# Gated attention between projection slabs: other portion sizes, operands ahead of slab remainders, decay banks swapped, the gated output stored by tiles

## The chip, the cores and the metric

The kernel runs on one core of one Trainium2 chip. The time is device time of one execution in microseconds (us); the shown time of a kernel is the median of its runs. The engines are TensorE (PE, with its weight loads PEld), VectorE (DVE), ScalarE (ACT), GpSimd (POOL) and SyncE (SP); all run their own instruction streams and meet at semaphores.

## What is computed

One inference step of a decoder layer for 1024 prompt tokens and 8 sample tokens (1032 columns), width 1024. The layer has three parallel branches (gated linear attention, mLSTM, S5), then cross-attention and a convolutional FFN. What matters here is the gated linear attention (4 heads of 64 keys and 128 values), with the gating of the mLSTM branch beside it:

```python
a_pre = (ga @ P['w_gla_alpha'][l] + P['b_gla_alpha'][l]).astype(f32)
g = (jax.nn.log_sigmoid(a_pre) / GLA_TAU).reshape(B, T, GLA_HEADS, GLA_DK)
# per chunk of tokens, with state S:
b = jnp.cumsum(gi, axis=2)
diff = b[:, :, :, None, :] - b[:, :, None, :, :]
decay = jnp.exp(jnp.where(mask[:, :, None], diff, -jnp.inf))
att = jnp.einsum('bhid,bhjd,bhijd->bhij', qi, ki, decay)
o = (jnp.einsum('bhij,bhjv->bhiv', att, vi)
     + jnp.einsum('bhid,bhdv->bhiv', qi * jnp.exp(b), S))
y_b = head_rmsnorm(h_b, P['mlstm_head_norm'][l]) * jax.nn.sigmoid(mo.astype(f32))
```

The input projection `hn @ P['w_in'][l]` gives all of q, k, v, gates and merge gates; it is the largest user of PE in the first half of the kernel.

## The kernel before

**Slabs and k-steps.** Every weight matrix is cut into slabs of 128 output columns by 1024 inputs. SP loads slab n into one of two slots of WRAW; ACT rounds it to WH (`act_hi`, L259) and DVE forms the remainder WL = WRAW - WH (`dve_lo`, L264). PE multiplies in three parts (WH with XH at L270, WH with XL at L271, WL with XH at L273); one k-step (128 inputs) is nine matmuls of 344 columns, in three banks of PSUM, and a slab is eight k-steps. A slot of WH and WL is free for slab n+2 when slab n is done.

**Filling.** 40 of the slabs (`FILL_SLAB`) are not computed in one go. The table `FILL` deals their 320 k-steps out in portions, and `pe_fill(point)` puts a portion between two pieces of a branch's own work, so that PE has something to do while DVE and ACT prepare the next piece. At the end of each slab `act_fill` copies the three banks to a staging tile (STAGE, L331, released by `fl_ready`), increments `fl_free`, and rounds the slab after next; `dve_fill` forms its remainder; SP stores the staging tile to DRAM. From the fourth slab on all filled slabs use the same banks 0 to 2 (`fill_bank`), since the branch's own work holds banks 3 to 7. So the first matmul of a slab waits for `fl_free` of the slab before it.

**Gated attention (`pe_gla`, `act_gla`, `dve_gla`).** Two passes (`hp`) over pairs of heads, each with 80 k-steps of filling. A pass transposes the values (L1851), fills portion a, transposes the decayed keys (L1862) and forms the sample states (L1867), fills b and c, forms the chunk states (L1876), fills d, and then goes through eight levels of the decayed score matrix. In level l PE multiplies the level's queries and keys (L1891, 32 small matmuls into banks 3 to 6, `gl_p`) and fills portion l; DVE copies the level's scores into ATT under a mask (L1810, `gl_att`). DVE also makes the operands of level l+1: two differences (L1803, L1804, `gl_d`), then ACT's two exponentials (L1664, L1665, `gl_e`), then two products (L1807, L1808, `gl_qk`). PE's level l+1 waits for `gl_qk` of its operands and `gl_att` of level l. Before, a pass has portions a=6, b=1, c=1, d=8, six k-steps for each level, o=8 and t=8. In a pass DVE ends each level with the remainder of the slab that ended in the portion before (`dve_fill` after the masked copy), and ACT takes the slab's staging copy right after the exponentials of the same level number.

**Ahead of it.** `pe_gla_decay` multiplies WALPHA with GT (L1835, 16 rows) for both passes into accumulator slots 0 (banks 0 to 2) and 1 (banks 3 to 5), does one small product for the head norm (L1190, behind ACT's square L1181, `hn_sq`), waits for both of ACT's copies of the accumulators to AXB (L1629, `gl_x`), and projects the four slabs of the mLSTM's output gate (`pe_project` with SL_MO, G_MO; the first of them uses slot 1). ACT and DVE gate the tiles of MQ one after the other (`gated`, L1555 and L1561, `ml_y`); after the fourth, POOL stores all of MQ to scratch_yb in one DMA (L1569, `yb_stored`). VTOK and ATT lie where MQ lay, so ACT's copy VTOK (L1653) and DVE's clearing of ATT (L1777) wait for that store.

**The mLSTM's start.** `dve_mlstm` clears and fills small tiles (L1403 to L1407) ahead of the first head's KE (L1410), for which PE's L1501 waits.

Of the kernel before, what the change touches and what calls it, by code (L numbers as in the profile page):

```python
# [96 lines left out]
        (("a", 1), ("b", 2), ("c", 5), ("d", 5), ("f", 2), ("g", 1))]  # L97
FILL += [(f"m{h}{p}", k) for h in range(4) for p, k in
         (("a", 1), ("b", 4), ("c", 3), ("d", 3), ("e", 3), ("f", 2))]
FILL += [(f"g{p}{c}", k) for p in range(2) for c, k in  # L100
         (("a", 6), ("b", 1), ("c", 1), ("d", 8), *((str(l), 6) for l in range(LEVELS)), ("o", 8), ("t", 8))]
FILL_AT = {p: i for i, (p, k) in enumerate(FILL)}
FILL_SLAB = [n for first, count in ((SL_ZC, 4), (SL_MQ, 8), (SL_GQ, 8), (SL_Z, 20)) for n in range(first, first + count)]
FILL_SCALE = [1.0] * 4 + [128.0 ** -0.5] * 4 + [1.0] * 4 + [64.0 ** -0.5] * 2 + [1.0] * 26
# [32 lines left out]
def program(nc, I, O):  # L137
    ctx = ExitStack()
    with ctx:
# [48 lines left out]
        def acc(slot):  # L188

            return ps[:, 3 * slot:3 * slot + 3, 0:TG]  # L190

        def t3(ap):

            return ap.rearrange("p (a b) -> p a b", b=TG)
# [1158 lines left out]
        def dve_mlstm(dve, st):  # L1353
# [37 lines left out]
            tt(R8[3][:, :], R8[3][:, :], R8[2][:, :], SU_)  # L1391
            nc.vector.tensor_tensor(R8[4][:, :], li[:, T:N], R8[2][:, :], SU_).then_inc(ml_e, 1)
            dve.wait_ge(ml_e, 1)
            dve_project(dve, SL_MV + 2, 1)
            dve.wait_ge(ml_rows, 8)
            tt(ROWR[96:100, :], ROWS[64:68, 0:T], ROWR[64:68, :].bitcast(F32), SU_)
# [5 lines left out]
            dve_project(dve, SL_MV + 3, 1)  # L1402
            L(nc.vector.memset(V1[:, :, 128:129], 1.0))  # L1403
            L(nc.vector.memset(CC[:, 0, :], 0.0))
            L(nc.vector.memset(KSW[:, :], 0.0))
            L(nc.vector.memset(VSW[:, :], 0.0))
            L(nc.vector.tensor_reduce(FOURTH[:, :], IDENT.rearrange("p (m j) -> p j m", j=4), AX.X, AD))  # L1407
            for h in range(4):
                dve.wait_ge(ml_pe, ml_at("tr", h + 1))
                nc.vector.tensor_tensor(KE[:, :, :], two(5), ECOL[:, :, h:h + 1].to_broadcast([128, 8, 128]),  # L1410
# [154 lines left out]
        mo_act, mo_dve = gated(G_MO, SL_MO, 0, ACT.Sigmoid, MQT)  # L1565

        def pool_store_yb(pool):
            pool.wait_ge(ml_y, 4)
            pool.dma_start(I["yb"], MQT).then_inc(yb_stored, 16)  # L1569

# [51 lines left out]

        def act_gla_decay(act, st):
            act.wait_ge(ml_dve, ml_did("qn", 4))
            for hp in range(2):
                act.wait_ge(gl_a, hp + 1)
                nc.scalar.activation(t3(AX_[:, hp, :]), acc(hp), ACT.Identity, bias=BALPHA[:, hp:hp + 1]).then_inc(gl_x, 1)  # L1629
            act_headnorm_square(act, MQT)  # L1630
            act_headnorm_root(act, 0)
            for hp in range(2):
                act.wait_ge(gl_abs, hp + 1)
                st.link(nc.scalar.activation(LX[:, hp, :], LX[:, hp, :], ACT.Exp, scale=-1.0))
                nc.scalar.activation(LX[:, hp, :], LX[:, hp, :], ACT.Ln, bias=1.0).then_inc(gl_ln, 1)
            for m in range(4):
                mo_act(act, m)

        def act_gla(act, st):
# [9 lines left out]
            for hp in range(2):  # L1649
                act.wait_ge(gl_tr, 2 * hp + 1)  # L1650
                if hp == 0:
                    act.wait_ge(yb_stored, 16)
                nc.scalar.activation(VTOK[:, :, :], four(3), ACT.Copy).then_inc(gl_v, 1)  # L1653
                act_fill(act, f"g{hp}a")
                act.wait_ge(gl_tr, 2 * hp + 2)
                nc.scalar.activation(KD[:, :, :], two(3), ACT.Copy).then_inc(gl_kdt, 1)
                act_fill(act, f"g{hp}b")
                act_fill(act, f"g{hp}c")
                act_fill(act, f"g{hp}d")
                for l in range(1, LEVELS):  # L1660
                    act.wait_ge(gl_d, (LEVELS - 1) * hp + l)
                    q_, k_ = (QT[:, :], KTL[:, :]) if l % 2 else (TMP[:, 0, 0:T], TMP[:, 1, 0:T])
                    q_, k_ = halves(q_, l), halves(k_, l)
                    nc.scalar.activation(q_[:, :, 1, :], q_[:, :, 1, :], ACT.Exp).then_inc(gl_e, 1)  # L1664
                    nc.scalar.activation(k_[:, :, 0, :], k_[:, :, 0, :], ACT.Exp).then_inc(gl_e, 1)  # L1665
                    act_fill(act, f"g{hp}{l - 1}")
                act.wait_ge(gl_p, LEVELS * hp + LEVELS)
                nc.scalar.activation(QT[:, :], GB[:, hp, 0:T], ACT.Exp).then_inc(gl_qe, 1)
                act_fill(act, f"g{hp}{LEVELS - 1}")

                act.wait_ge(gl_o, hp + 1)
                nc.scalar.activation(ATT[:, :, :], four(3), ACT.Square).then_inc(gl_osq, 1)
                act.wait_ge(gl_ms, hp + 1)
                nc.scalar.activation(GMS[:, :], GMS[:, :], ACT.Sqrt, bias=EPSC, scale=1.0 / 128).then_inc(gl_rt, 1)
                act_fill(act, f"g{hp}o")
                act.wait_ge(gl_ot, hp + 1)
                for h2 in range(2):
                    nc.scalar.activation(GVT[:, 2 * hp + h2, 0:T].rearrange("p (c i) -> p c i", i=128),
                                         two(3 + 2 * h2), ACT.Copy, scale=GLAN[:, 2 * hp + h2:2 * hp + h2 + 1]).then_inc(gl_oo, 1)
                act.wait_ge(gl_os, hp + 1)  # L1680
                nc.scalar.activation(GVT[:, 2 * hp:2 * hp + 2, T:N], ps[:, 7, 384:400].rearrange("p (b h) -> p h b", h=2),
                                     ACT.Copy).then_inc(gl_oso, 1)
                if hp == 0:
                    start(1)
                else:
                    act.wait_ge(gl_oso, 2)
                    act_headnorm_square(act, GVT)
                act_fill(act, f"g{hp}t")
# [26 lines left out]
        def dve_gla(dve, st):  # L1715
# [38 lines left out]
            for hp in range(2):  # L1754
# [18 lines left out]
                dve.wait_ge(gl_kv, hp + 1)  # L1773
                nc.vector.tensor_tensor(GS[:, :, :], GS[:, :, :], two(5), AD).then_inc(gl_sn, 1)
                if hp == 0:
                    dve.wait_ge(yb_stored, 16)
                L(nc.vector.memset(ATT[:, :, :], 0.0))  # L1777
                dve_fill(dve, f"g{hp}c")
                dve.wait_ge(gl_sn, hp + 1)
# [2 lines left out]
                for c in range(NCH):  # L1782
                    for h2 in range(2):
# [5 lines left out]
                        if h2:  # L1789
                            ins.then_inc(gl_sz, 1)  # L1790
                            dve.wait_ge(gl_sz, 8 * hp + c + 1)
                dve_fill(dve, f"g{hp}d")
                for l in range(LEVELS):
                    n = LEVELS * hp + l
                    if l + 1 < LEVELS:
# [10 lines left out]
                        qq, kk = halves(GQT[:, hp, 0:T], l + 1), halves(GKT[:, hp, 0:T], l + 1)  # L1806
                        nc.vector.tensor_tensor(q_[:, :, 1, :], q_[:, :, 1, :], qq[:, :, 1, :], M).then_inc(gl_qk, 1)  # L1807
                        nc.vector.tensor_tensor(k_[:, :, 0, :], k_[:, :, 0, :], kk[:, :, 0, :], M).then_inc(gl_qk, 1)  # L1808
                    dve.wait_ge(gl_p, n + 1)
                    nc.vector.copy_predicated(ATT[:, :, :], LVL[:, l, :].unsqueeze(1).to_broadcast([128, 16, 128]),  # L1810
                                              four(3)).then_inc(gl_att, 1)
                    dve.wait_ge(gl_att, n + 1)
                    if l + 1 < LEVELS:
                        dve_fill(dve, f"g{hp}{l}")
                dve.wait_ge(gl_qe, hp + 1)
                nc.vector.tensor_tensor(QT[:, :], QT[:, :], GQT[:, hp, 0:T], M).then_inc(gl_qe2, 1)
                dve_fill(dve, f"g{hp}{LEVELS - 1}")
# [11 lines left out]
        def pe_gla_decay(pe):  # L1829
            pe.wait_ge(fl_free, 20)  # L1830
            pe.wait_ge(ml_on, 4)
            pe.wait_ge(consts_in, 32)
            for hp in range(2):
                for t in range(NTG):
                    last = pe.matmul(banks(hp)[t], WALPHA[:, hp * 128:hp * 128 + 128], GT[0:16, t * TG:(t + 1) * TG],  # L1835
                                     start=True, stop=True)
                last.then_inc(gl_a, 1)
            pe_headnorm(pe, 0)
            pe.wait_ge(gl_x, 2)
            pe_project(pe, SL_MO, G_MO, 4)  # L1840

        def pe_gla(pe):
            pe.wait_ge(acc_free[1], (G_MO + 4) // 2)
# [1128 lines left out]
```

## Time and profile before

| | before |
|---|---|
| median of 3 runs | 2257.79 us (2255.55 to 2263.89) |
| the profiled execution, its time | 2255.92 us |
| the profiled execution, its span | 2253.9 us |
| PE busy | 2186.2 us, 97% of the span |
| DVE, ACT, POOL busy | 1155.6, 605.5, 283.3 us |
| mean granted clock of PE | 0.992 |
| gated attention on PE, both passes | 622.7 to 934.9 us |

PE's idle time is what other engines can still cost; the other engines' idle time costs nothing by itself. The view of waits says what PE waited for, and the view of windows gives the granted clock of a stretch (1.00 is 2.4 GHz, 0.50 is 1.2 GHz).

### The profile page before, as it was taken

To read this page: it belongs to the slowest core of one execution; us is meant where nothing else is said; L and a number is where in the kernel's file an instruction comes from. 1 tells how busy PE (TensorE), PEld (TensorE's weight loads), DVE (VectorE), ACT (ScalarE), POOL (GpSimd) and SP (SyncE) were. 2 spreads that over 40 slices of the span, in tenths; PEclk is the share of its full clock that TensorE was granted. 3 is DMA by queue.
4 is the path that set the end of the run, shared out by engine and by line. 5 is a ranking of instruction groups with operands and counts; after the bars stand their busy time and mean duration, and the time that the engine had idled before them with its cause. 6 is when DMAs were issued, how large, how long until landed. Compare 5 with 4: busy or idle time off the path is not lost.

```text
span 2253.9 us, 34099 instructions
## 1 busy us (share of the span) xinstructions
PE 2186.2 (97%) x14582; PEld 2139.1 (95%) x14582; DVE 1155.6 (51%) x1334; ACT 605.5 (27%) x765; POOL 283.3 (13%) x439
## 2 busy tenths in 40 slices
PE   6899999999999999999999999999999999999997
PEld 6899999999989999999999988999999999999997
DVE  6613656345454354235644234446656655656657
ACT  5313334333322322333322034221111111111113
POOL 6886920000000000000000000000000000000001
PEclk9999999999999999999999999999999999999998
DMA  7312115122331222235412143111111111111112
GB/s 264 112 66 73 67 55 179 49 86 77 133 116 66 85 78 84 105 141 178 141 47 82 41 174 153 47 49 48 47 47 47 47 47 47 47 47 47 47 47 80
DMA packets 50366, 191.36 MB, mean 85 GB/s; under 512 B 5824, under 2 KB 11264, under 8 KB 46768
## 3 DMA queue, kind: packets, MB, share of 16 engines
q1 hardware_dynamic: 37472, 119.39, 15.4%
q0 software_dynamic: 10752, 52.74, 6.2%
q10 hardware_dynamic: 2016, 17.35, 2.0%
q8 instruction: 104, 1.70, 0.3%
q14 instruction: 22, 0.18, 0.0%
HBM read 152.53 MB, written 35.93 MB: 84 GB/s over the span
## 4 chain that ended last, share of the span: by engine, by line
PE 89%; DVE 4%; issue 3%; ACT 2%; DMA 2%; POOL 0%; DVEq 0%; ACTq 0%; POOLq 0%
PE ps L270 26%; PE ps L271 25%; PE ps L273 25%; PE ps L1891 1%; PE ps L2235 1%; PE ps L2211 1%; DMA WRAW<-in_wslabs 1%; DVE WL L264 1%; ACT STAGE L331 1%; PE ps L2245 1%; DVE TMP L630 1%; ACT WH L259 1%; DVE XL L447 0%; DVE XR L2685 0%; DMA scratch_yb<-MQ 0%
## 5 line engine op out<-in xcount | busy, mean ns | idle before, releaser
L270 PE MATMUL ps<-XH,WH 128*128 128x344 f32 x1752 | 565.1, 325 | 20.9 <-ACT STAGE L331 12.5
L271 PE MATMUL ps<-XL,WH 128*128 128x344 f32 x1560 | 495.5, 321 | 0.0
L270 PE MATMUL ps<-XN,WH 128*128 128x344 f32 x1248 | 398.6, 321 | 0.2 <-DVE WL L264 0.2
L271 PE MATMUL ps<-XN,WH 128*128 128x344 f32 x1248 | 397.0, 321 | 0.0
L273 PE MATMUL ps<-XH,WL 128*128 128x344 f32 x1752 | 371.8, 320 | 0.0
L264 DVE TENSOR_TENSOR WL<-WRAW,WH 128x1024 fp32r<-128x1024 f32 x177 | 219.8, 1242 | 281.5 <-ACT WH L259 280.9
L270 PEld LDWEIGHTS ps<-XH,WH 128*128 128x128 f32 x1752 | 330.6, 189 | 32.6 <-issue 24.8
L259 ACT ACTIVATE WH<-WRAW 128x1024 fp32r<-128x1024 f32 x177 | 186.6, 1054 | 529.2 <-PE ps L273 509.6
L271 PEld LDWEIGHTS ps<-XL,WH 128*128 128x128 f32 x1560 | 294.8, 189 | 0.1
L273 PEld LDWEIGHTS ps<-XH,WL 128*128 128x128 f32 x1752 | 293.9, 188 | 0.0
L273 PE MATMUL ps<-XN,WL 128*128 128x344 f32 x1248 | 264.1, 319 | 0.0
L270 PEld LDWEIGHTS ps<-XN,WH 128*128 128x128 f32 x1248 | 234.7, 188 | 1.1 <-issue 0.9
L271 PEld LDWEIGHTS ps<-XN,WH 128*128 128x128 f32 x1248 | 234.5, 188 | 0.5 <-issue 0.5
L273 PEld LDWEIGHTS ps<-XN,WL 128*128 128x128 f32 x1248 | 209.2, 188 | 0.0
L270 PE MATMUL ps<-HH,WH 128*128 128x344 f32 x480 | 151.9, 319 | 0.0
L271 PE MATMUL ps<-HL,WH 128*128 128x344 f32 x480 | 151.8, 320 | 0.0
L2631 DVE TENSOR_TENSOR UB<-ps,RB 128x1032 f32<-128x1032 f32 x44 | 54.2, 1232 | 174.2 <-PE ps L273 168.4
L2649 DVE TENSOR_TENSOR XR<-XR,ps 128x1032 f32<-128x1032 f32 x80 | 98.2, 1227 | 34.5 <-PE ps L273 34.5
L331 ACT ACTIVATE STAGE<-ps 128x1032 f32<-128x1032 f32 x40 | 41.2, 1031 | 269.7 <-PE ps L273 269.7
L273 PE MATMUL ps<-HH,WL 128*128 128x344 f32 x480 | 101.7, 320 | 0.0
L2438 POOL DMA_DIRECT2D out_up_state<-UPS x1 | 0.6, 584 | 719.1 <-DVE UPS L2613 719.1
L270 PEld LDWEIGHTS ps<-HH,WH 128*128 128x128 f32 x480 | 90.3, 188 | 0.0
(541 smaller groups left out, 3130.5 us busy)
## 6 DMA issues: line engine op xcount, KB each, us to landing
WRAW<-in_wslabs SPq DMA_DIRECT2D x177, 512.0 KB, 3.4
scratch_spill<-STAGE SPq DMA_DIRECT2D x40, 516.0 KB, 2.7
ZS<-scratch_spill POOLq DMA_DIRECT2D x24, 516.0 KB, 5.6
XIN<-in_xT POOLq DMA_DIRECT2D x1, 4128.0 KB, 17.2
XR<-in_xT ACTq DMA_DIRECT2D x2, 2064.0 KB, 7.9
out_y<-XR SPq DMA_DIRECT2D x12, 344.0 KB, 2.5
CACHES<-in_ck ACTq DMA_DIRECT2D x4, 1024.0 KB, 13.7
CACHES<-in_cv ACTq DMA_DIRECT2D x4, 1024.0 KB, 16.1
```

What stands on the lines that cost most here:

```text
L259: nc.scalar.activation(WH[:, slot], WRAW[:, slot], ACT.Copy).then_inc(w_hi, 1)
L264: nc.vector.tensor_tensor(WL[:, slot], WRAW[:, slot], WH[:, slot].bitcast(F32), ALU.subtract).then_inc(w_lo, 1)
L270: pe.matmul(out[t], WH[:, slot, w, :], xh(k, t), start=(k == 0), stop=False)
L271: pe.matmul(out[t], WH[:, slot, w, :], xl(k, t), start=False, stop=False)
L273: last = pe.matmul(out[t], WL[:, slot, w, :], xh(k, t), start=False, stop=(k == nk - 1))
L331: nc.scalar.activation(t3(staged(g)), acc(fill_bank(g)), ACT.Copy, scale=FILL_SCALE[g]).then_inc(fl_free, 1)
L630: nc.vector.scalar_tensor_tensor(out=TMP[:, kt % 2, :], in0=XIN[:, kt, :], scalar=GAIN[:, 0, kt:kt + 1], in1=RB[:, :], op0=ALU.mult, op1=A ...
L1891: last = pe.matmul(two(3 + 2 * h2)[:, c, :], k_[pr, chunk(c)], q_[pr, chunk(c)], start=True, stop=True)
L2211: last = pe.matmul(score_bank(t, h), QX[:, 2 * h + dh, t * 128:t * 128 + 128], MK2[:, 2 * h + dh, :], start=(dh == 0), stop=(dh == 1))
L2235: last = pe.matmul(two(out_bank(t))[:, 2 * h + dv, :], MV2[:, mh, c:c + 128], PT[t % 2][:, h, mh, :], start=(mh == 0), stop=(mh == 1))
L2631: nc.vector.tensor_tensor(t3(UB[:, k % 2, 2:N + 2]), acc((g + k) % 2), t3(RB[:, :]), M).then_inc(acc_free[(g + k) % 2], 1)
L2649: nc.vector.tensor_tensor(t3(x), t3(x), acc(gg % 2), AD).then_inc(acc_free[gg % 2], 1)
```

## The change

- The portions of the two passes differ now, and nearly all have four or eight k-steps. First pass: a=8, b=4, c=4, d=8, levels 4 4 4 4 8 4 4 8, o=8, t=8. Second pass: a=6, b=1, c=1, d=8, levels 4 4 8 8 4 4 8 8, o=8, t=8. The sum stays at 80 a pass. A slab ends only where a portion ends.
- In a level, DVE takes the slab remainder after the products of the next level and ahead of the masked copy; ACT takes the staging copy of portion l-2 (for level 1, that of d) behind the exponentials of level l.
- The decay products of the first pass go to slot 1 and those of the second to slot 0. ACT squares for the head norm ahead of its copies to AXB. PE starts the first output-gate slab after the first of these copies, and the other three after the second.
- POOL stores MQ in four DMAs, each behind the gate of its tile; whoever waited for 16 at `yb_stored` waits for 64.
- In the mLSTM, DVE clears KSW and VSW and forms FOURTH three slabs earlier in its stream, ahead of the remainder of the third value slab.

```diff
+FILL += [(f"g{p}{c}", k) for p, (start, levels) in enumerate((((8, 4, 4), (4, 4, 4, 4, 8, 4, 4, 8)),
+                                                              ((6, 1, 1), (4, 4, 8, 8, 4, 4, 8, 8)))) for c, k in
+         (*zip("abc", start), ("d", 8), *((str(l), k) for l, k in enumerate(levels)), ("o", 8), ("t", 8))]
...
         def pool_store_yb(pool):
-            pool.wait_ge(ml_y, 4)
-            pool.dma_start(I["yb"], MQT).then_inc(yb_stored, 16)
+            for m in range(4):
+                pool.wait_ge(ml_y, m + 1)
+                pool.dma_start(I["yb"][:, m, :], MQT[:, m, :]).then_inc(yb_stored, 16)
...
             act.wait_ge(ml_dve, ml_did("qn", 4))
+            act_headnorm_square(act, MQT)
             for hp in range(2):
                 act.wait_ge(gl_a, hp + 1)
-                nc.scalar.activation(t3(AX_[:, hp, :]), acc(hp), ACT.Identity, bias=BALPHA[:, hp:hp + 1]).then_inc(gl_x, 1)
-            act_headnorm_square(act, MQT)
+                nc.scalar.activation(t3(AX_[:, hp, :]), acc(1 - hp), ACT.Identity, bias=BALPHA[:, hp:hp + 1]).then_inc(gl_x, 1)
...
-                act_fill(act, f"g{hp}d")
                 for l in range(1, LEVELS):
...
-                    act_fill(act, f"g{hp}{l - 1}")
+                    act_fill(act, f"g{hp}{l - 2}" if l >= 2 else f"g{hp}d")
+                act_fill(act, f"g{hp}{LEVELS - 2}")
...
-                dve_fill(dve, f"g{hp}d")
                 for l in range(LEVELS):
...
+                    dve_fill(dve, f"g{hp}{l - 1}" if l else f"g{hp}d")
                     dve.wait_ge(gl_p, n + 1)
...
-                    if l + 1 < LEVELS:
-                        dve_fill(dve, f"g{hp}{l}")
...
             pe_headnorm(pe, 0)
+            assert G_MO % 2 == 1
+            pe.wait_ge(gl_x, 1)
+            pe_project(pe, SL_MO, G_MO, 1)
             pe.wait_ge(gl_x, 2)
-            pe_project(pe, SL_MO, G_MO, 4)
+            pe_project(pe, SL_MO + 1, G_MO + 1, 3)
```

DVE in the first pass, from the end of the chunk states (SZ) to the second masked copy. WL is a slab's remainder, QT and KTL (odd levels) or TMP (even levels) are the operands. Before:

```order
L264 TENSOR_TENSOR WL<-WRAW,WH 128x1024 [waits w_hi,gl_sz]
L1803 TENSOR_TENSOR QT<-GB 128x512
L1804 TENSOR_TENSOR KTL<-GB 128x512 [waits dve_step]
L1807 TENSOR_TENSOR QT<-QT,GQ 128x512 [waits gl_e]
L1808 TENSOR_TENSOR KTL<-KTL,GK 128x512
L1810 COPY_PREDICATED ATT<-LVL,ps 128x2048 [waits gl_p]
L1803 TENSOR_TENSOR TMP<-GB 128x256x2 [waits gl_att]
L1804 TENSOR_TENSOR TMP<-GB 128x256x2 [waits dve_step]
L1807 TENSOR_TENSOR TMP<-TMP,GQ 128x256x2 [waits gl_e]
L1808 TENSOR_TENSOR TMP<-TMP,GK 128x256x2
L1810 COPY_PREDICATED ATT<-LVL,ps 128x2048 [waits gl_p]
```

And now:

```order
L1804 TENSOR_TENSOR QT<-GB 128x512 [waits gl_sz]
L1805 TENSOR_TENSOR KTL<-GB 128x512 [waits dve_step]
L1808 TENSOR_TENSOR QT<-QT,GQ 128x512 [waits gl_e]
L1809 TENSOR_TENSOR KTL<-KTL,GK 128x512
L265 TENSOR_TENSOR WL<-WRAW,WH 128x1024 [waits w_hi]
L1812 COPY_PREDICATED ATT<-LVL,ps 128x2048 [waits gl_p]
L1804 TENSOR_TENSOR TMP<-GB 128x256x2 [waits gl_att]
L1805 TENSOR_TENSOR TMP<-GB 128x256x2 [waits dve_step]
L1808 TENSOR_TENSOR TMP<-TMP,GQ 128x256x2 [waits gl_e]
L1809 TENSOR_TENSOR TMP<-TMP,GK 128x256x2
L1812 COPY_PREDICATED ATT<-LVL,ps 128x2048 [waits gl_p]
```

The remainder of the slab that ended in portion d has moved behind the operands of level 1.

ACT at the same place, from the staging copy of c's slab on (the pairs on QT, KTL and TMP are the exponentials). Before:

```order
L331 ACTIVATE STAGE_54<-ps 128x1032 [waits fl_stored,fl_ready]
L259 ACTIVATE WH<-WRAW 128x1024 [waits w_loaded0]
L1664 ACTIVATE QT<-QT 128x512 [waits gl_d]
L1665 ACTIVATE KTL<-KTL 128x512
L1664 ACTIVATE TMP<-TMP 128x256x2 [waits gl_d]
L1665 ACTIVATE TMP<-TMP 128x256x2
L331 ACTIVATE STAGE_54<-ps 128x1032 [waits fl_stored,fl_ready]
L259 ACTIVATE WH<-WRAW 128x1024 [waits w_loaded1]
L1664 ACTIVATE QT<-QT 128x128x4 [waits gl_d]
L1665 ACTIVATE KTL<-KTL 128x128x4
```

And now:

```order
L1665 ACTIVATE QT<-QT 128x512 [waits gl_d]
L1666 ACTIVATE KTL<-KTL 128x512
L332 ACTIVATE STAGE_54<-ps 128x1032 [waits fl_stored,fl_ready]
L260 ACTIVATE WH<-WRAW 128x1024 [waits w_loaded1]
L1665 ACTIVATE TMP<-TMP 128x256x2 [waits gl_d]
L1666 ACTIVATE TMP<-TMP 128x256x2
L1665 ACTIVATE QT<-QT 128x128x4 [waits gl_d]
L1666 ACTIVATE KTL<-KTL 128x128x4
L332 ACTIVATE STAGE_54<-ps 128x1032 [waits fl_stored,fl_ready]
L260 ACTIVATE WH<-WRAW 128x1024 [waits w_loaded0]
```

The first staging copy shown of now (the slab that ends with portion d) stands behind the exponentials of level 1, and the next one (the slab that ends with portion 1) behind those of level 3.

ACT at the end of the mLSTM, around the copies to AXB; the row on TMP is the head norm's square, the row on RB its root. Before:

```order
L1341 ACTIVATE RS_127<-ps 128x8 [waits ml_pe]
L1629 ACTIVATE AXB<-ps,SC 128x1032 [waits gl_a,ml_dve]
L1629 ACTIVATE AXB<-ps,SC 128x1032 [waits gl_a]
L1181 ACTIVATE TMP<-MQ 128x32
L1186 ACTIVATE RB<-ps,SC 128x32 [waits hn_sum]
```

And now:

```order
L260 ACTIVATE WH<-WRAW 128x1024 [waits w_loaded0]
L1342 ACTIVATE RS_127<-ps 128x8 [waits ml_pe]
L1182 ACTIVATE TMP<-MQ 128x32 [waits ml_dve]
L1632 ACTIVATE AXB<-ps,SC 128x1032 [waits gl_a] x2
L1187 ACTIVATE RB<-ps,SC 128x32 [waits hn_sum]
```

The square has moved ahead of both copies.

## Rows read from the trace of the kernel before

**Rows 1.** The page: its span, and each engine's busy time, share, instructions.

```profile
span 2253.9 us, 34099 instructions
PE 2186.2 (97%) x14582; PEld 2139.1 (95%) x14582; DVE 1155.6 (51%) x1334; ACT 605.5 (27%) x765; POOL 283.3 (13%) x439
```

**Rows 2.** Waits of PE, whole span: waiting line, releaser, us in total, times, longest.

```profile
PE ps L270 <- ACT STAGE L331: 12.5, 13, 1.2
...
PE ps L1862 <- ACT VTOK L1653: 2.3, 1, 2.3
...
PE ps L1501 <- DVE KE L1410: 1.7, 1, 1.7
...
PE ps L1190 <- ACT TMP L1181: 1.3, 1, 1.3
```

**Rows 3.** The same view for 575 to 940 us.

```profile
PE ps L270 <- ACT STAGE L331: 9.7, 8, 1.2
```

**Rows 4.** The chain that ended last: start, us, what; score products of both passes.

```profile
655.60 1.99 PE ps L1891 x32
666.27 1.99 PE ps L1891 x32
...
736.19 1.98 PE ps L1891 x32
...
810.45 1.99 PE ps L1891 x32
...
891.04 1.99 PE ps L1891 x32
```

**Rows 5.** Timeline, 686 to 694 us: start, us, engine, line, what [idle before, releaser].

```profile
686.30 1.03 ACT L331 ACTIVATE STAGE<-ps 128x1032 f32<-128x1032 f32 x1 [9.16 <-PE ps L273]
...
688.39 1.23 DVE L264 TENSOR_TENSOR WL<-WRAW,WH 128x1024 fp32r<-128x1024 f32 x1 [5.46 <-ACT WH L259]
...
689.53 0.68 DVE L1803 TENSOR_TENSOR TMP<-GB 128x512 f32<-128x512 f32 x1
...
692.15 0.69 DVE L1807 TENSOR_TENSOR TMP<-TMP,GQ 128x512 f32<-128x512 f32 x1 [1.22 <-ACT TMP L1665]
...
693.37 2.48 DVE L1810 COPY_PREDICATED ATT<-LVL,ps 128x2048 f32<-128x2048 uint8 x1
```

**Rows 6.** Timeline of PE, VTOK's reader and what follows; of ACT, VTOK itself.

```profile
635.63 1.09 PE L1862 MATMUL ps<-CF,QT 128*128 128x128 f32 x8 [2.35 <-ACT VTOK L1653]
...
633.71 1.88 ACT L1653 ACTIVATE VTOK<-ps 128x2048 f32<-128x2048 f32 x1 [4.87 <-DMA scratch_yb<-MQ]
```

**Rows 7.** DMA issues: what, queue, count, KB each, median us to landing.

```profile
scratch_yb<-MQ POOLq DMA_DIRECT2D x1, 2064.0 KB, 8.1
...
out_c_s<-CS POOLq DMA_DIRECT2D x4, 512.0 KB, 2.9
```

**Rows 8.** Timeline, 569 to 576 us: decay products, copies, square, first gate matmul.

```profile
569.38 3.96 PE L1835 MATMUL ps<-GT,WALPHA 16*128 16x344 f32 x12
...
571.47 1.12 ACT L1629 ACTIVATE AXB<-ps,SC 128x1032 f32<-128x1032 f32 x1 [1.81 <-PE ps L1835]
...
574.39 0.22 ACT L1181 ACTIVATE TMP<-MQ 128x32 f32<-128x32 f32 x1
...
575.11 0.63 PE L270 MATMUL ps<-XH,WH 128*128 128x344 f32 x1
```

**Rows 9.** Windows: stretch, length, busy time of PE, PEld, DVE, ACT, POOL; granted clock, DMA.

```profile
569.30:572.70 3.40, 3.40 (x14) 2.20 (x13) 1.67 (x4) 1.48 (x3) 0.80 (x2) 1.00 0.64 212
572.70:579.50 6.80, 5.47 (x19) 4.84 (x18) 3.38 (x7) 5.34 (x7) 2.44 (x4) 0.50 0.94 347
```

**Rows 10.** Timeline of DVE at the mLSTM's third value slab and first head.

```profile
400.73 1.22 DVE L264 TENSOR_TENSOR WL<-WRAW,WH 128x1024 fp32r<-128x1024 f32 x1 [7.37 <-ACT WH L259]
...
415.45 0.17 DVE L1405 MEMSET KSW<- 128x128 f32 x1
...
416.32 1.22 DVE L1410 TENSOR_TENSOR KE<-ps,ECOL 128x1024 f32<-128x1024 f32 x1
```

More of the change, by code:

```diff
@@ L99 @@
          (("a", 1), ("b", 4), ("c", 3), ("d", 3), ("e", 3), ("f", 2))]
-FILL += [(f"g{p}{c}", k) for p in range(2) for c, k in
-         (("a", 6), ("b", 1), ("c", 1), ("d", 8), *((str(l), 6) for l in range(LEVELS)), ("o", 8), ("t", 8))]
+FILL += [(f"g{p}{c}", k) for p, (start, levels) in enumerate((((8, 4, 4), (4, 4, 4, 4, 8, 4, 4, 8)),
+                                                              ((6, 1, 1), (4, 4, 8, 8, 4, 4, 8, 8)))) for c, k in
+         (*zip("abc", start), ("d", 8), *((str(l), k) for l, k in enumerate(levels)), ("o", 8), ("t", 8))]
 FILL_AT = {p: i for i, (p, k) in enumerate(FILL)}
@@ L1393, in dve_mlstm @@
             dve.wait_ge(ml_e, 1)
+            L(nc.vector.memset(KSW[:, :], 0.0))
+            L(nc.vector.memset(VSW[:, :], 0.0))
+            L(nc.vector.tensor_reduce(FOURTH[:, :], IDENT.rearrange("p (m j) -> p j m", j=4), AX.X, AD))
             dve_project(dve, SL_MV + 2, 1)
@@ L1404, in dve_mlstm @@
             L(nc.vector.memset(CC[:, 0, :], 0.0))
-            L(nc.vector.memset(KSW[:, :], 0.0))
-            L(nc.vector.memset(VSW[:, :], 0.0))
-            L(nc.vector.tensor_reduce(FOURTH[:, :], IDENT.rearrange("p (m j) -> p j m", j=4), AX.X, AD))
             for h in range(4):
@@ L1651, in act_gla @@
                 if hp == 0:
-                    act.wait_ge(yb_stored, 16)
+                    act.wait_ge(yb_stored, 64)
                 nc.scalar.activation(VTOK[:, :, :], four(3), ACT.Copy).then_inc(gl_v, 1)
@@ L1775, in dve_gla @@
                 if hp == 0:
-                    dve.wait_ge(yb_stored, 16)
+                    dve.wait_ge(yb_stored, 64)
                 L(nc.vector.memset(ATT[:, :, :], 0.0))
@@ L1834, in pe_gla_decay @@
                 for t in range(NTG):
-                    last = pe.matmul(banks(hp)[t], WALPHA[:, hp * 128:hp * 128 + 128], GT[0:16, t * TG:(t + 1) * TG],
+                    last = pe.matmul(banks(1 - hp)[t], WALPHA[:, hp * 128:hp * 128 + 128], GT[0:16, t * TG:(t + 1) * TG],
                                      start=True, stop=True)
```

## The prediction

> **What bounds the kernel now.** I began with the page: PE is busy for 2186.2 of 2253.9 us [rows 1], so no other engine bounds the kernel, and a change that leaves PE's work alone can win only what PE waits. The view of waits puts names to that [rows 2]; the four rows there are those that the change touches. The largest is a matmul of a fill waiting for ACT's staging copy: 13 times, 12.5 us, and 8 of them, 9.7 us, fall in the gated attention [rows 3]. They are slab ends in the middle of a portion: the next slab uses the same banks, so PE stands until the copy is out. The other three are single waits: 2.3 us for VTOK, 1.7 for KE, 1.3 for the head norm's square. The chain that ended last shows the price of a slab end better than the wait does [rows 4]. Between the first two score products lie 10.67 us (655.60 to 666.27): six k-steps without a wait and the 1.99 us of the score product. All seven intervals of a pass take 736.19 - 655.60 = 80.59 us, where seven of 10.67 would be 74.69. So the four broken portions of a pass cost 5.90 us, 1.48 each: the wait, and the emptying and refilling of PE around it. The second pass has the same, 891.04 - 810.45 = 80.59.
>
> **The portions.** Each slab now ends with a portion, and behind it comes a piece of the branch's own work. Inside the levels that is a score product of 1.99 us. The staging copy takes 1.03 us [rows 5] and starts about 0.1 us behind the slab's last matmul, so it is out after 1.1 us, and 0.85 us are left. If ACT is free at that moment, all eight broken portions go: 2 x 5.90 = **11.8 us**. The matmuls stay the same in number, and no portion is added or dropped.
>
> Whether ACT is free, and whether DVE keeps up with the shorter portions, has to be walked through. A k-step is (10.67 - 1.99) / 6 = 1.447 us, so a level with four takes 1.99 + 5.79 = 7.78 us on PE, against 10.67 before. From rows 5, DVE and ACT need: from the staging copy's start to the remainder's start 2.09 us (688.39 - 686.30), for the remainder 1.14 us until the next instruction starts, for the masked copy 2.5, from the first difference of the next operands to the end of both exponentials 2.62 (692.15 - 689.53), and to the end of the products 3.84 (693.37 - 689.53). Count from a slab end, where a score product starts, into two four-step portions:
> - remainder 2.2 to 3.3; masked copy 3.3 to 5.85; operands of the level after next 5.85 to 9.7, in the new order.
> - PE: score product to 1.99, four k-steps to 7.78. The next score product needs the masked copy (5.85) and has 1.9 us to spare; it ends at 9.77.
> - second masked copy 9.9 to 12.4; differences and exponentials to 15.0; PE's slab ends at 9.77 + 5.79 = 15.56. ACT is done with the exponentials 0.5 us before, and copies at once.
>
> So one pair takes 15.56 us on PE and 1.14 + 2 x (2.5 + 3.84) = 13.8 us on DVE: DVE keeps up, but with little left. The narrowest place is the staging copy behind the exponentials: 0.5 us, and 0.85 us behind it, 1.35 in all. An eight-step portion adds 5.79 us of room. What stands behind the moved staging copy on ACT is the rounding of the slab after next, and on SP the store and the next load; PE needs that slab a whole slab (eight k-steps, 11.6 us) later. All of that is idle-time work now, and I cost it at nothing; if it were late, it would show as waits for WL.
>
> **The values and the store.** PE waited 2.35 us for VTOK, which ended at 633.71 + 1.88 = 635.6 [rows 6]; ACT had waited 4.87 us for the store of MQ. Two edits each remove this alone. Portion a grows from six to eight k-steps, 2.9 us, so that PE gets there at 635.63 - 2.35 + 2.9 = 636.2, later than VTOK. And the last of four stores is a quarter of 2064 KB: the nearest row, 512 KB from the same queue, lands after 2.9 us against 8.1 [rows 7], so VTOK starts up to 5 us sooner. Portions b and c grow too (four k-steps each against one), and the levels of this pass have eight fewer: the sum of a pass stays. Gain **2.4 us**, and no more, since both cover the same wait. The three earlier stores are issued while PE works on slabs of 11 us; POOL has nothing queued behind them but the load of GS, which used to come after the one large store anyway.
>
> **The head.** The decay products run from 569.38 for 3.96 us. The square came at 574.39 because it stood behind both copies to AXB; now it stands ahead of them and behind nothing that is late, so PE's 1.33 us of waiting for it go [rows 2, 8]. Behind it PE would wait for `gl_x`: the first copy (571.47, 1.12 us) moves back by the square's 0.22 us to about 572.8, and frees just the banks of the first output-gate slab, so no wait takes its place. Gain 1.3 us at the same clock.
>
> The clock is the open term here. It was granted at 1.00 while the decay products ran, with PE busy for all of 569.30 to 572.70, and at 0.50 (1.2 GHz) from 572.70 to 579.50 [rows 9]. It fell before the wait began (569.38 + 3.96 = 573.3). So I take it that the fall stays. If the low stretch ends at the same time, 1.3 us more of PE's work lies in it, at half speed, and 0.65 of the gain is lost again: 0.65 is one bound. If it does not come at all, the 4.4 us from 575.11 to 579.50 run at full speed and save 2.2 us more: 3.5 is the other. I take **1.3**, nearer the lower end, by the row that shows the fall ahead of the wait. The Trainium skill, page "TensorE: Matmul & The Clock Gate", section "Part 1: The HAM clock gate", says that the slow clock is what PE has by default and that activity releases it. By that rule a PE without the wait would keep the full clock or get it back sooner, and the head would give up to 3.5 us. Here the trace does not agree: PE was busy for the whole stretch ahead of the fall [rows 9].
>
> **KE.** Five small operations stood ahead of KE; three move away, and KE starts where KSW's clearing started, at 415.45 instead of 416.32 [rows 10]. PE waits 1.7 us there, so it waits 0.87 less: **0.9 us**. They go to where DVE stood for 7.37 us; their 0.87 us are hidden by that, and would cost 0.87 if that wait were not there.
>
> Writing the output-gate projection as one slab and three gives PE more instructions in its program, none more to execute except a loop's start; I cost it at nothing, and up to 0.3 us.
>
> **Sum.** 11.8 + 2.4 + 1.3 + 0.9 = 16.4 us. Against the profiled execution's own time of 2255.92 that gives 2239.5. The median of the runs is 2257.79, 1.9 us above it, which gives 2241.4; I take the middle, **2240.5 us**, 0.75% faster. From here to the end PE follows the same chain, and everything behind 935 us moves along with it.
>
> **Rivals.**
> - *The clock stays up* (chance 0.12): 2.2 us more than the forecast, 2238.3. The rule cited above is for it, the order of events in rows 8 and 9 against it.
> - *The slab ends wait on* (0.08): the staging copies stand behind the exponentials, and if DVE's chain is more than 1.35 us later than I walked it, PE waits at them as before. Without the 11.8 us, 4.6 remain: 2252.3, within 0.5%. Against it: every duration of the walk is from this trace.
> - *The gain is given back later* (0.05): something behind 935 us comes at its own time, not at PE's, and PE meets it sooner. Then up to 16.4 us come back, 2257. Against it: the waits of PE in rows 2 are on engines that follow PE, not on transfers.
> - *DVE becomes the bound of the four-step portions* (0.04), the one that ends slower. There are ten of them (six in the first pass, four in the second). If the masked copy or the operands take longer among the other work, PE waits at each; it is even at 1.64 us each. A wait as long as the one in rows 2 and 8, with a low stretch beside it as in rows 9, costs 1.33 + 2.2 = 3.5 us; ten of them take 35 from the forecast's gain of 16.4, and the time is 2240.5 + 35 = 2275.5. For it: 13.8 of 15.56 us of DVE is close. Against it: PE waited 2.35 us at VTOK [rows 6] without any lasting loss.
>
> **How the numbers follow.** My forecast has 0.71. About 0.5% of the time, 11.3 us, is what a measurement of this kernel tells from no change; the forecast and the first rival lie beyond it (0.83 faster), the second and third within it (0.13), the fourth on the other side (0.04). The range reaches from the first rival, with the refill around the single waits gained as well, 2236, to the forecast on the median's base with half of the slab ends still waiting, 2241.4 + 5.9, rounded up to 2248.
>
> **What would show it.** In the profile after: no waits for STAGE in the gated attention; score products of the first pass 7 x 1.99 + 32 x 1.447 = 60.2 us from first to last, of the second 13.9 + 40 x 1.447 = 71.8; no wait for VTOK; the square ahead of the copies and the first gate matmul about 0.45 us behind the decay products; a wait for KE of about 0.8 us. Waits of L1891's successor for ATT, or for STAGE behind exponentials, would make it wrong, and so would new waits behind 935 us.

## The result, and the profile after

The changed kernel takes 2249.23 us (median of 9 runs, 2242.86 to 2251.04) against 2263.89 us (9 runs, 2255.55 to 2271.03) for the kernel before in the same comparison: ratio 0.9942, 95% interval 0.9927 to 0.9957. It is 0.58% faster, as forecast in sign. The difference is 14.7 us, where 16.4 were forecast. The time is 8.7 us above the forecast 2240.5 and 1.2 us above the upper end of its range, 2248. The profiled execution took 2248.31 us.

The page of the changed kernel, its span and its busy times, beside [rows 1]:

```profile
span 2246.5 us, 34093 instructions
PE 2192.4 (98%) x14582; PEld 2146.3 (96%) x14582; DVE 1155.4 (51%) x1334; ACT 605.2 (27%) x765; POOL 283.9 (13%) x442
```

PE's waits over the whole span, the rows that answer to [rows 2] (waiting line, releaser, us in total, times, longest):

```profile
PE ps L271 <- ACT STAGE L332: 2.8, 5, 0.6
...
PE ps L1502 <- DVE KE L1411: 0.8, 1, 0.8
```

STAGE fell from 12.5 us to 2.8, KE from 1.7 to 0.8, and the rows for VTOK and for the square are gone. The same view for 560 to 940 us, where [rows 3] had 9.7 us, has no row at all.

The chain that ended last, the score products of both passes, beside [rows 4]:

```profile
668.82 1.99 PE ps L1894 x32
676.66 1.99 PE ps L1894 x32
...
700.22 1.99 PE ps L1894 x32
713.73 1.99 PE ps L1894 x32
...
729.43 1.99 PE ps L1894 x32
...
806.52 1.99 PE ps L1894 x32
...
878.44 1.99 PE ps L1894 x32
```

A level with four k-steps takes 7.84 us, one with eight 13.51. First to last: 60.61 us in the first pass and 71.92 in the second, where the forecast had 60.2 and 71.8.

The head, timeline of the changed kernel beside [rows 8] (start, us, engine, line, what, idle time before and its releaser), and its granted clock beside [rows 9] (length; busy time of PE, PEld, DVE, ACT, POOL; clock; DMA):

```profile
572.88 6.09 PE L1835 MATMUL ps<-GT,WALPHA 16*128 16x344 f32 x12
...
574.86 0.23 ACT L1182 ACTIVATE TMP<-MQ 128x32 f32<-128x32 f32 x1 [1.70 <-DVE MQ L1469]
...
575.57 1.12 ACT L1632 ACTIVATE AXB<-ps,SC 128x1032 f32<-128x1032 f32 x1 [0.48 <-PE ps L1835]
...
578.90 0.64 PE L1191 MATMUL ps<-TMP,CF 128*128 128x32 f32 x2
...
579.35 0.63 PE L271 MATMUL ps<-XH,WH 128*128 128x344 f32 x1
```

```profile
574.30:584.40 10.10, 10.10 (x29) 7.71 (x28) 3.83 (x11) 6.68 (x8) 3.25 (x5) 0.50 0.83 301
```

The square is ahead of the copies, and the first gate matmul starts 0.38 us behind the end of the decay products (572.88 + 6.09 = 578.97), about as said. But the decay products took 6.09 us in place of 3.96: at 574.1 us, with four of the twelve started and PE busy throughout, the clock fell to 0.50 (1.2 GHz), and it came back only 10.2 us later, at 584.3.

### The profile page after: what moved, and what is told of

Read it like the earlier page. It is cut to its first block, busy times and chain, and to the rows that moved or that the text cites. A ratio compares the mean times of both kernels' runs of the same rounds, so it can differ in the third digit from the quotient of the medians.

```text
span 2246.5 us, 34093 instructions
## 1 busy us (share of the span) xinstructions
PE 2192.4 (98%) x14582; PEld 2146.3 (96%) x14582; DVE 1155.4 (51%) x1334; ACT 605.2 (27%) x765; POOL 283.9 (13%) x442
## 3 DMA queue, kind: packets, MB, share of 16 engines
q1 hardware_dynamic: 37472, 119.39, 15.5%
## 4 chain that ended last, share of the span: by engine, by line
PE 93%; DVE 4%; ACT 1%; DMA 1%; issue 0%; POOL 0%; DVEq 0%; ACTq 0%; POOLq 0%
PE ps L271 27%; PE ps L272 26%; PE ps L274 26%; PE ps L1894 1%; PE ps L2238 1%; PE ps L2214 1%; DMA WRAW<-in_wslabs 1%; DVE WL L265 1%; PE ps L2248 1%; DVE TMP L631 0%; DVE XR L2688 0%; ACT WH L260 0%; DVE XL L448 0%; PE ps L2227 0%; PE ps L1079 0%
## 6 DMA issues: line engine op xcount, KB each, us to landing
XIN<-in_xT POOLq DMA_DIRECT2D x1, 4128.0 KB, 17.6
```

## The experiments

In none of these kernels is a part of the computation left out.

**The two kernels again.** No edit.

> The kernel before, unchanged, for a second profile and more times. Theory A (the forecast's base was off, its terms were not): the low-clock stretches of PE fall differently from execution to execution, so this profile shows them at other places or in another total than the first (five stretches, 34.8 us in all), its time lies in 2255 to 2271, the median near 2264, and the STAGE, VTOK and KE waits are again 12.5, 2.3 and 1.7 us within 0.3. Rival B (the low stretches belong to the kernel, and the change added some): the same five stretches, 34.8 us within 3.4.

> The changed kernel, unchanged, for a second profile and more times. Theory A: 2243 to 2251 again; no PE wait in the gated attention, score products 60.6 and 71.9 us from first to last; low-clock stretches at other places than the first profile's (21, 76, 107, 342, 404, 574, 1301, 2237 us), so that the stretch from the decay products to the second head norm product, 352.3 us in the first profile, moves by up to 2 us with them. Rival B: the same eight stretches within 3.4 us of their total, 55 us.

Measured side by side: the kernel before 2258.17 us (12 runs) and, as the reference, 2265.32 (17 runs), 7 us apart for one and the same program, so the first is not near the 2264 that theory A named; the changed kernel 2248.23 (6 runs, 2243.86 to 2252.17; ratio 0.9932, 0.9910 to 0.9955). Over all comparisons of this study the kernel before has 74 runs, from 2255.51 to 2271.35, median 2262.57; the changed kernel has 15, from 2242.86 to 2252.17, median 2248.78. The view of spans and mean granted clocks, in the order before, before again, after, after again:

```profile
core 0: 2253.9 us, clock 0.992
```
```profile
core 0: 2266.9 us, clock 0.987
```
```profile
core 0: 2246.5 us, clock 0.989
```
```profile
core 0: 2246.7 us, clock 0.988
```

The waits of the second profile of before are those of the first:

```profile
PE ps L270 <- ACT STAGE L331: 12.5, 13, 1.2
...
PE ps L1862 <- ACT VTOK L1653: 2.4, 1, 2.4
...
PE ps L1501 <- DVE KE L1410: 1.7, 1, 1.7
```

So the 13.0 us between two executions of the same program do not come from the waits that the change touches; 7.5 of them lie ahead of the first decay product. The first profile has five low-clock stretches, 35.9 us within the span (the expectation had 34.8), the second has nine, 58.1 us. Four of the five come back near the same places (20, 75, 573 to 577 us and the end), the one at 337 us does not, and five are new. Span times clock is what the span would be at full clock if all of it went at PE's pace, that is, with the low stretches counted at half their length: 2253.9 - 18.0 = 2235.9 and 2266.9 - 29.0 = 2237.9 us. The difference is nearly all clock. At the decay products one stretch lasts 6.8 us in [rows 9], and in the second profile twice that:

```profile
577.50:591.00 13.50, 12.17 (x32) 8.98 (x32) 4.72 (x12) 7.55 (x9) 3.25 (x5) 0.50 0.90 337
```

The Trainium skill, page "TensorE: Matmul & The Clock Gate", section "Part 1: The HAM clock gate", says that the number of matmuls that run at the slow clock at a kernel's start varies from run to run of one kernel. Here the low clock of the whole kernel varies too, 36 us against 58. Theory A stands on its main point, the waits. The places speak for both: the second profile of the changed kernel has seven stretches, five of them near places of the first one's eight. Rival B has one thing more for it: both profiles of the changed kernel have 51 to 53 us of low clock, neither as little as 36. The rest came as theory A said: no PE wait from 560 to 940 us, and score products of 60.6 and 71.9 us from first to last.

For the changed kernel the spans with the low stretches at half are 2221.0 and 2220.4. Against 2235.9 and 2237.9 the change is worth 16.2 us at equal clock. The times of all runs, each multiplied by its own clock, say nearly the same: 2238.6 as the mean of 65 runs of before (those whose clock is listed), 2223.0 of 15 runs of after, 15.7 us apart.

**The new order with the old portions.** The table of before, the rest as in the changed kernel:

```diff
-... (((8, 4, 4), (4, 4, 4, 4, 8, 4, 4, 8)), ((6, 1, 1), (4, 4, 8, 8, 4, 4, 8, 8))) ...
+... (((6, 1, 1), (6, 6, 6, 6, 6, 6, 6, 6)), ((6, 1, 1), (6, 6, 6, 6, 6, 6, 6, 6))) ...
```

> The changed kernel with the portions of the kernel before (6, 1, 1 and six in every level), in the new order. Theory A: slabs end inside portions again, four in each pass, so the waits for STAGE are back: 9.7 us or more in the gated attention, score products at least 80.6 us from first to last in each pass. Two of the four come two k-steps into a portion (1.99 + 2 x 1.45 = 4.9 us behind the score product's start), where ACT still has the exponentials ahead of the copy (they end at about 7.1 us), so these may be 2.2 us longer than in the kernel before, and a pass 85.0. Time 11.8 to 21 us above the changed kernel, 2260 to 2269. Rival B (the order carries the gain): score products 74.7 us (seven of 10.67) and no STAGE waits, time level with the changed kernel.

2271.93 us (10 runs; before beside it 2262.75; ratio 1.0040, 1.0026 to 1.0054): 23 above the changed kernel, slower than before. PE's waits from 575 to 940 us, and ACT's timeline at the first slab that ends two k-steps into a portion:

```profile
PE ps L271 <- ACT STAGE L332: 17.6, 8, 3.2
```
```profile
674.77 0.63 ACT L1665 ACTIVATE QT<-QT 128x512 f32<-128x512 f32 x1 [8.18 <-DVE KTL L1805]
675.30 0.61 ACT L1666 ACTIVATE KTL<-KTL 128x512 f32<-128x512 f32 x1
675.82 1.01 ACT L332 ACTIVATE STAGE<-ps 128x1032 f32<-128x1032 f32 x1
```
```profile
676.98 0.62 PE L271 MATMUL ps<-XH,WH 128*128 128x344 f32 x1 [3.19 <-ACT STAGE L332]
```

The copy stands behind two exponentials that come late, and PE waits 3.19 us in place of 1.2. Eight waits of 4 x 3.2 and 4 x 1.2 make the 17.6. From the first to the last score product a pass takes 86.0 us (forecast 85.0). Theory A held in its mechanism, and the order alone loses; the time lies 3 us above theory A's 2260 to 2269, and beside two of the four long waits stands a low-clock stretch of 3.4 us, which theory A had not counted.

**The new portions with the old order.** The first lines are ACT's; in DVE's the remainder moves from ahead of the masked copy to behind it.

```diff
+                act_fill(act, f"g{hp}d")
                 for l in range(1, LEVELS):
...
-                    act_fill(act, f"g{hp}{l - 2}" if l >= 2 else f"g{hp}d")
-                act_fill(act, f"g{hp}{LEVELS - 2}")
+                    act_fill(act, f"g{hp}{l - 1}")
...
-                    dve_fill(dve, f"g{hp}{l - 1}" if l else f"g{hp}d")
+                    if l + 1 < LEVELS:
+                        dve_fill(dve, f"g{hp}{l}")
```

> The changed kernel with its portions of four and eight, but with the order of the kernel before in the levels: DVE's remainder behind the masked copy, ACT's staging copy of portion l-1 behind the exponentials of level l. Theory A (the portions carry the 11.8 us, the order is there to fit them): a slab still ends only where a portion ends, so there is no wait for STAGE in the gated attention; the staging copy now stands ahead of the next exponentials and delays them by up to 1.1 us in four-step levels, which the 1.9 us to spare take. Score products 60.6 and 71.9 us from first to last within 1 us each; time level with the changed kernel within 2 us. Rival B (the order carries it): waits for ATT or for the operands of up to 1.1 us at the ten four-step levels, score products 5 us or more longer in each pass, time up to 10 us above the changed kernel.

2258.97 us (10 runs, ratio to before 0.9990, 0.9976 to 1.0003): no better than before, and 10.2 above the changed kernel, about as rival B said. The score products take 68.0 and 75.9 us from first to last, 7.4 and 4.0 longer than in the changed kernel; rival B had 5 or more for each. The wait for STAGE is gone from the gated attention, and another has taken its place. PE's waits from 575 to 940 us, then DVE's timeline over one such level, then PE's score product:

```profile
PE ps L1896 <- DVE ATT L1812: 9.5, 5, 2.0
```
```profile
670.13 1.23 DVE L265 TENSOR_TENSOR WL<-WRAW,WH 128x1024 fp32r<-128x1024 f32 x1 [7.42 <-ACT WH L260]
671.27 0.68 DVE L1805 TENSOR_TENSOR QT<-GB 128x512 f32<-128x512 f32 x1
...
674.57 0.69 DVE L1810 TENSOR_TENSOR KTL<-KTL,GK 128x512 f32<-128x512 f32 x1
675.28 2.43 DVE L1812 COPY_PREDICATED ATT<-LVL,ps 128x2048 f32<-128x2048 uint8 x1
```
```profile
677.85 3.05 PE L1896 MATMUL ps<-QT,KTL 64*128 64x128 f32 x32 [2.00 <-DVE ATT L1812]
```

The price is near rival B's, the mechanism neither theory's: it is not ACT's copy that delays the exponentials, it is the remainder. It waits for ACT's rounding and holds up the differences (671.27), and with them products, masked copy and the next score product. DVE had sat idle for 7.42 us just before. Theory A had left the remainder out. In the changed kernel the same slab end looks like this (DVE, then ACT at the pair's second slab end):

```profile
666.87 0.69 DVE L1809 TENSOR_TENSOR KTL<-KTL,GK 128x512 f32<-128x512 f32 x1
670.87 1.22 DVE L265 TENSOR_TENSOR WL<-WRAW,WH 128x1024 fp32r<-128x1024 f32 x1 [3.31 <-ACT WH L260]
672.12 2.50 DVE L1812 COPY_PREDICATED ATT<-LVL,ps 128x2048 f32<-128x2048 uint8 x1
...
678.69 2.49 DVE L1812 COPY_PREDICATED ATT<-LVL,ps 128x2048 f32<-128x2048 uint8 x1
```
```profile
683.21 0.62 ACT L1666 ACTIVATE KTL<-KTL 128x512 f32<-128x512 f32 x1
684.56 1.03 ACT L332 ACTIVATE STAGE<-ps 128x1032 f32<-128x1032 f32 x1 [0.73 <-PE ps L274]
```

The operands are done (666.87) before the remainder comes, and ACT has been idle for 0.73 us when the slab ends and the staging copy starts (the walk ahead had 0.5). Portions and order are one edit: each alone loses nearly all of it or more.

**The wait for VTOK, with neither, one or the other of its two edits.** The first kernel has both of these diffs, the second only the one on the portions, the third only the one on the store:

```diff
-... (((8, 4, 4), (4, 4, 4, 4, 8, 4, 4, 8)), ...
+... (((6, 1, 1), (4, 4, 8, 8, 4, 4, 8, 8)), ...
...
-            for m in range(4):
-                pool.wait_ge(ml_y, m + 1)
-                pool.dma_start(I["yb"][:, m, :], MQT[:, m, :]).then_inc(yb_stored, 16)
+            pool.wait_ge(ml_y, 4)
+            pool.dma_start(I["yb"], MQT).then_inc(yb_stored, 16)
```

> The changed kernel without either of the two edits at the values: MQ is stored in one DMA behind its last tile, and the first pass has the portions of the second (a=6, b=1, c=1, levels 4 4 8 8 4 4 8 8). Theory: PE's wait for VTOK is back at 2.3 to 2.4 us, and ACT waits some 4.9 us for the store. Rival (the new order or head already took the wait away): no wait, or under 0.5 us.

> The store in four tiles alone: first pass with a=6, b=1, c=1 and levels 4 4 8 8 4 4 8 8. The forecast said that the store alone removes the wait: VTOK starts up to 5 us sooner, PE's wait of 2.35 us is gone. Rival: the last quarter queues behind the earlier three and lands late; each microsecond less gained above 2.6 leaves that much of the wait.

> The larger portion a alone: MQ in one DMA, portions of the changed kernel (a=8). The forecast said that two k-steps more, 2.9 us, cover the wait of 2.35 us: no wait for VTOK, while ACT still waits some 4.9 us for the store. Rival: the wait moves with the longer DMA or portion b comes too soon for the keys, and 0.5 us or more of waiting stays at the transposes of keys or at the sample states.

With neither edit the wait is back, PE's only one from 560 to 940 us. Then PE's row at the same product with the larger portion alone, and the DMA issue with the four stores alone:

```profile
PE ps L1864 <- ACT VTOK L1654: 2.4, 1, 2.4
```
```profile
640.59 1.03 PE L1864 MATMUL ps<-CF,QT 128*128 128x128 f32 x8
```
```profile
scratch_yb<-MQ POOLq DMA_DIRECT2D x4, 516.0 KB, 3.3
```

Either edit alone clears it: from the first gate matmul to the second head norm product both kernels take 345.8 to 345.9 us, the one with neither 348.6, 2.7 more. Each of the three is one profiled execution; the three times, 2248.6 to 2249.4, are too close to tell apart, so this rests on the traces. With the larger portion alone ACT still waits 4.87 us for the store, and PE comes later; with the four stores alone ACT does not wait for the store at all. A quarter landed after 3.3 us (median of the four), near the row of 2.9 that the forecast took [rows 7].

**The head of before in the changed kernel, and 128 rows.** The first kernel undoes the head's edit (banks, square, waits). The second has the new head and pads WALPHA with zeros; the third has the old head and the padding; the fourth is the kernel before with the padding alone:

```diff
-        WALPHA = cst("WALPHA", [16, 256])
+        WALPHA = cst("WALPHA", [128, 256])
...
-... GT[0:16, t * TG:(t + 1) * TG],
+... GT[:, t * TG:(t + 1) * TG],
...
-    a["walpha"] = f["w_gla_alpha"][0]
+    a["walpha"] = np.concatenate([f["w_gla_alpha"][0], z((112, 256), np.float32)], 0)
```

> The changed kernel with the head of the kernel before: decay products in their old banks, the square behind both copies, one wait and one projection of four slabs. If the head's edit gives what the forecast said (1.3 us at the same clock), this is 1.3 us slower than the changed kernel, at the edge of what the times tell, and PE waits 1.3 us for the square again. If the edit made the low-clock stretch at the decay products longer (10.2 us in the changed kernel's profile, 6.8 in that of before), this kernel shows 6.8 again and is level with the changed kernel or up to 1 us faster.

> The changed kernel with the decay products over 128 rows in place of 16: WALPHA is padded with 112 rows of zeros, so the result and the number of products and their columns stay. If the clock falls at the decay products because they use few rows, there is no low stretch there, the products take 12 x 0.29 = 3.5 us in place of 6.09, and the kernel is up to 5.1 us faster than the changed kernel (10.24 us at half speed), about 2244. If the fall comes from what lies ahead of them (small products and waits at the end of the mLSTM), the low stretch stays within 3.4 us and the time is the changed kernel's within 0.1%.

> The changed kernel with 128-row decay products and the head of the kernel before (old banks, square behind both copies, one wait, one projection of four). With no low clock at the head, the head's edit shows by itself: the forecast gave it 1.3 us at the same clock, so from the first decay product to the first gate matmul this takes 5.0 to 5.2 us against 3.70 in the kernel with 128 rows and the new head. Where PE then waits for the square with nothing to do, the clock may fall there; in that case the head costs up to 2.2 us more. In the other case the time is 1.3 us above that kernel's 2241.6, at the edge of what the times tell.

> The kernel before with one edit: WALPHA padded with 112 rows of zeros, so that the decay products run over 128 rows in place of 16 (same result, same number of products). If the 16-row products make the clock fall, the low stretch at 570 us (6.8 and 13.7 us in two profiles of the kernel before) is gone, and the median falls by 3.4 to 6.8 us from the 2262 to 2265 of the kernel before, with less spread between executions. If the fall has another cause and the first run with 128 rows was luck, the low stretch is there and the time is level.

The old head takes 2247.73 us, level with the changed kernel's 2248.23 beside it; PE waits 1.3 us for the square again, and the low stretch is 10.2 us long as well. By times alone the head's edit is worth nothing that can be told. With 128 rows there is no fall. The changed kernel with the new head, then with the old one, then the clock of the former around the products:

```profile
576.88 3.72 PE L1835 MATMUL ps<-GT,WALPHA 128*128 128x344 f32 x12
...
580.58 0.40 PE L271 MATMUL ps<-XH,WH 128*128 128x344 f32 x1
```
```profile
571.49 3.72 PE L1835 MATMUL ps<-GT,WALPHA 128*128 128x344 f32 x12
...
576.53 0.41 PE L1191 MATMUL ps<-TMP,CF 128*128 128x32 f32 x2 [1.33 <-ACT TMP L1182]
...
576.85 0.42 PE L271 MATMUL ps<-XH,WH 128*128 128x344 f32 x1
```
```profile
576.90:580.40 3.50, 3.50 (x14) 2.35 (x14) 1.78 (x5) 1.58 (x4) 0.92 (x2) 1.00 0.62 226
580.60:583.60 3.00, 3.00 (x22) 3.00 (x21) 2.68 (x5) 2.93 (x4) 2.13 (x4) 1.00 0.83 248
```

At full clock the head takes 580.58 - 576.88 = 3.70 us, with the old edit 576.85 - 571.49 = 5.36: the edit is worth 1.66 there, the wait of 1.33 and the refill (expected 5.0 to 5.2 and 3.70).

With the new head and 128 rows the kernel takes 2241.64 us (6 runs; ratio to before 0.9906, 0.9884 to 0.9929), the fastest of this study; with the old head 2244.16 (4 runs). Since the kernel before with 128 rows showed no gain (2263.58 against 2262.75), the fastest one was run again:

> The changed kernel with 128-row decay products again, unchanged, for more times and a second profile. If the 6 us against the changed kernel are the missing low-clock stretch at the decay products, the median is again 2241 to 2243, no low stretch lies between 560 and 940 us in the profile, and the first gate matmul comes 3.7 us behind the first decay product. If the first set of times was a lucky one, the median is 2246 or more, and a low stretch stands somewhere in 560 to 940 us, as in the kernel before with 128 rows, where it stood behind the wait for VTOK.

2245.24 us (6 runs, ratio 0.9925, 0.9903 to 0.9946), between the two expectations. Its profile again has no low stretch from 560 to 940 us and the gate matmul 3.7 us behind the first decay product. The twelve runs together have the median 2242.4 (2239.10 to 2247.80), against 2248.8 for the 15 of the changed kernel, and all twelve lie below that; the means are 4.9 us apart. By the ratios to before alone the second set (0.9925) is not told apart from the changed kernel (0.9942 and 0.9932). Multiplied by their clocks the twelve runs give 2223.2 us, the 15 of the changed kernel 2223.0: what the padding gains is clock (mean 0.9909 against 0.9887). In the kernel before the padding did its work at the head (clock 1.00), but in that profile the clock fell later, behind the wait for VTOK (PE's row, then the clock):

```profile
642.07 1.09 PE L1862 MATMUL ps<-CF,QT 128*128 128x128 f32 x8 [2.36 <-ACT VTOK L1653]
```
```profile
643.90:647.30 3.40, 3.40 (x12) 2.67 (x11) 2.11 (x2) 0.32 (x1) 0.53 (x1) 0.54 0.03 5
```

That is one stretch of 3.4 us, 1.7 us of time. The ten runs have a mean clock of 0.9900, hardly more than the 0.9896 of before. Why the median shows no gain at all is open; its interval (0.9976 to 1.0007) leaves room for up to 5 us.

## Why the prediction was wrong, step by step

- *The portions (11.8 us) and VTOK (2.4 us): right.* From the first gate matmul to the second head norm product PE took 345.8 us in the changed kernel's profile and 359.8 in before's. A fair difference needs the clock out: with 128 rows there is no low stretch in it and it is 343.6, and before with 128 rows has 359.4 with the one stretch of 3.4 us, 357.7 without its 1.7. The difference is 14.1 us; forecast 14.2. That the order was needed for it, and that either of VTOK's two edits suffices, the runs with one part showed.
- *KE (0.9 us): right*, 1.7 to 0.8.
- *The head (1.3 us): right in its mechanism, 1.66 at full clock*, and not visible with 16 rows: from the first decay product to the first gate matmul the two profiles of before took 5.7 and 8.7 us, those of the changed kernel 6.5 and 7.1. That the clock's fall stays was right as well; it did so in all ten profiles with 16-row products. But its length was taken from one profile (6.8 us), and it is 6.8, 10.2 or 13.7.
- *The sum (16.4 us) was nearly right, and what it was taken from was wrong.* At equal clock the change is worth 15.7 us (16.2 by the profiles). From the first decay product to the second head norm product, where all terms but KE lie, the profiles of before took 365.6 and 368.9 us, those of the changed kernel 352.3 both times; with the low stretches counted at half, 362.1 twice and 347.2 twice. That is 14.9 us; forecast 15.5. The step that failed reads "against the profiled execution's own time of 2255.92 ... I take the middle": 2240.5 + 16.4 = 2256.9 was the base. Of 74 runs of before, only five are as fast as 2255.92 or faster, and eleven as 2257.79; the median is 2262.57, 5.7 us above the base. A sign of it was in the table, the granted clock of 0.992, though only more runs could show how high that is: no run among the 65 with a listed clock has a higher one, and by their clocks they fall into 18 at 0.987 to 0.988 (median 2265.9), 25 at 0.989 to 0.990 (2262.7) and 22 at 0.991 to 0.992 (2258.3).
- *The rest.* All runs of the changed kernel have the median 2248.8, 8.3 us above the forecast: 5.7 of base, 0.7 of the sum, and 1.9 of clock, since the changed kernel's runs have a mean clock of 0.9887 and before's 0.9896. Whether the change itself brings that lower clock, or the 15 runs are a small sample, is not settled.
- *The rivals.* The clock did not stay up. No slab end waited on. Nothing was given back behind the gated attention: from the second head norm product to the end it is 1321.4 and 1318.7 us in two profiles of the changed kernel, 1319.0 and 1321.2 in two of before. DVE did not become the bound: the staging copy, the narrowest place, had 0.73 us to spare. The run with the old order shows that DVE holds PE up once a remainder stands ahead of the operands; five waits and one low stretch then made 10.2 us, where this rival's price was ten waits of 3.5.
- *The range* (2236 to 2248) was built from uncertain costs of the change and the two bases, 1.9 us apart. Runs of before, shown as 2255.55 to 2263.89, were already wider apart than most of those costs. With the slowest of them as the upper base it would have reached to 2263.89 - 16.4 + 5.9 = 2253.4.

## What to carry to other kernels

A sum of savings can be right to a microsecond and the time still miss, if the base is one execution: compare its granted clock with those of more runs, or state the forecast as a difference and put the spread of the base into the range. Where portions of filler work are cut to end with a buffer, the order of the engines behind them has to move with it: here the cut alone and the order alone both lost what the two together won. Before a wait between two engines is priced, look at whether PE's clock falls beside it, and at products that use few rows: here padding them with zeros cost no instruction and kept the full clock at the head, which by the means gained the changed kernel about 5 us, more than the edit of the head, and the kernel before nothing that could be told.

## What the runs showed of the hardware

- The clock fell at the twelve 16-row decay products in all ten profiles that have them, with PE busy without a gap (with four products started in the changed kernel's profile, two in the second of before, then 0.50), and in none of the four with 128 rows of which 112 are zeros. The padded products take no longer: 3.72 us for twelve, against 3.96 for those with 16 rows in [rows 8], of which the last 0.6 us ran at 0.50.
- One unchanged program spread over 16 us (74 runs), while two profiles had the waits shown above the same to 0.1 us, and spans that agree within 2 us with the low stretches counted at half.
- Beside waits of PE of 2 to 3 us there was sometimes a low stretch of 3.4 us: at two of the four waits of 3.19 us for STAGE with the order alone (0.51 from 676.8 us on), behind one of the five waits of up to 2.0 us for ATT with the portions alone, behind the 2.36 us for VTOK in before with 128 rows. The same VTOK wait had none in before's own two profiles and in the kernel with neither of VTOK's edits.
